# A streaming encoder layer: GpSimd's arithmetic ahead of the MLP moved to two other engines, two prefix jobs instead of three, earlier x loads

**Trace summary.** How to read it: one execution, slowest core, us unless ns; L and a number is a source line. 1 busy time by engine, 2 the same in 40 slices (tenths; PEclk the granted TensorE clock), 3 DMA queues, 4 the chain that set the end, 5 groups by cost and what they waited for, 6 DMA issues and landing times.

```text
span 1000.0 us, 13737 instructions; the slowest of 8 cores (993.9 to 1000.1 us)
## 1 busy us (share of the span) xinstructions
PE 850.9 (85%) x4580; PEld 454.7 (45%) x4580; DVE 470.3 (47%) x679; ACT 427.5 (43%) x665; POOL 192.5 (19%) x145
## 2 busy tenths in 40 slices
PE   1855499379799679996899989999899997999995
PEld 0422245134355347553455545555455553555552
DVE  6577728145513643675322573136642456325213
ACT  2656463255444565674223632146330572324201
POOL 0354235050300501432100150002200132001100
PEclk9877799789899989998899989999899998999998
DMA  8875276948593588868624594446925479256251
GB/s 235 180 194 76 70 118 86 186 95 143 84 175 86 100 167 182 242 223 197 229 101 159 190 276 155 158 155 187 294 96 170 164 199 277 98 168 195 71 189 72
DMA packets 64418, 161.03 MB, mean 161 GB/s; under 512 B 15968, under 2 KB 49248, under 8 KB 52064
## 3 DMA queue, kind: packets, MB, share of 16 engines
q1 hardware_dynamic: 56688, 137.66, 44.4%
q0 software_dynamic: 7664, 22.51, 16.8%
HBM read 161.00 MB, written 34.25 MB: 195 GB/s over the span
## 4 chain that ended last, share of the span: by engine, by line
PE 68%; DVE 11%; DMA 7%; ACT 5%; issue 5%; SPq 1%; POOL 1%; DVEq 0%; ACTq 0%; POOLq 0%
PE ps L646 22%; PE ps L627 17%; PE ps L401 9%; PE ps L523 5%; DVE ti L1083 4%; DMA xall<-xT 4%; PE ps L468 3%; PE ps L458 3%; PE ps L419 3%; PE ps L387 3%; DMA r<-w_in_a 2%; PE ps L438 2%; DVE ti L1076 1%; DMA yc_spill<-r 1%; DVE hn L1164 1%
## 5 line engine op out<-in xcount | busy, mean ns | idle before, releaser
L646 PE MATMUL ps<-r 128*128 128x428 bf16 (+1 forms) x1280 | 240.4, 348 | 27.4 <-DVE r L1342 14.2
L627 PE MATMUL ps<-hn,r 128*128 128x428 bf16 (+1 forms) x1280 | 233.9, 342 | 1.3 <-ACT hn L844 1.2
L646 PEld LDWEIGHTS ps<-r 128*128 128x128 bf16 x1280 | 126.0, 99 | 138.6 <-issue 37.2
L627 PEld LDWEIGHTS ps<-hn,r 128*128 128x128 bf16 x1280 | 124.6, 98 | 105.7 <-issue 3.3
L988 ACT ACTIVATE r<-ps 128x428 f32<-128x428 f32 (+1 forms) x160 | 81.7, 520 | 133.1 <-PE ps L627 104.5
L1342 DVE TENSOR_TENSOR r<-r 128x428 bf16<-128x428 f32 (+1 forms) x120 | 87.1, 738 | 98.5 <-ACT r L988 98.3
L1519 POOL TENSOR_TENSOR r<-r 128x428 bf16<-128x428 f32 (+1 forms) x40 | 44.0, 1100 | 433.5 <-ACT r L988 433.5
L401 PE MATMUL ps<-hn,r 128*128 128x428 bf16 (+2 forms) x480 | 96.5, 357 | 0.6 <-DVE r L1153 0.3
L401 PEld LDWEIGHTS ps<-hn,r 128*128 128x128 bf16 x480 | 48.6, 102 | 45.7 <-issue 10.8
L1223 DVE TENSOR_TENSOR ps<-ps,rsH 128x428 f32<-128x428 f32 (+1 forms) x24 | 14.4, 602 | 108.0 <-PE ps L646 97.3
L387 PE MATMUL ps<-xall,onesM 128*128 128x428 bf16 (+3 forms) x112 | 29.2, 417 | 37.7 <-DVE xall L1039 18.8
(11 more groups left out here) (137 smaller groups left out, 995.4 us busy)
## 6 DMA issues: line engine op xcount, KB each, us to landing
r<-wdn_b SPq DMA_DIRECT2D x40, 1024.0 KB, 5.2
r<-wup_b SPq DMA_DIRECT2D x36, 1024.0 KB, 6.2
xall<-xT SPq DMA_DIRECT2D x8, 1712.0 KB, 17.5
wdn_b<-w_dn POOLq DMA_DIRECT2D x8, 1024.0 KB, 17.5
r<-w_in_b SPq DMA_DIRECT2D x8, 768.0 KB, 25.1
yT<-xall SPq DMA_DIRECT2D x3, 1712.0 KB, 13.5
wup_b<-w_up POOLq DMA_DIRECT2D x4, 1024.0 KB, 15.7
r<-w_up POOLq DMA_DIRECT2D x4, 1024.0 KB, 13.3
```

Of the source, the lines that this page charges most:

```text
L627: ins = e.matmul(b[:, :n], lhsT=wu[U % 4][:, k, mi * 128:(mi + 1) * 128], rhs=hn[:, k, :n], start=(k == 0), stop=(k == 7))
L646: ins = e.matmul(b[:, :n], lhsT=wd[(U + 2) % 3][:, k, :], rhs=hT[:, k, :n], start=(k == 0), stop=(k == 31))
```

**Old kernel.**

| stretch, us | PE busy | VectorE | ScalarE | GpSimd | granted PE clock | DMA share |
|---|---|---|---|---|---|---|
| 0-60 | 27.29 | 38.38 | 25.55 | 21.17 | 0.93 | 0.91 |
| 60-110 | 29.18 | 33.79 | 34.97 | 14.65 | 0.81 | 0.44 |
| 110-160 | 39.11 | 24.55 | 23.63 | 22.14 | 0.83 | 0.50 |
| 160-200 | 24.35 | 18.37 | 10.98 | 6.70 | 0.85 | 0.95 |
| 200-240 | 33.39 | 23.32 | 19.38 | 13.31 | 0.85 | 0.62 |
| 240-280 | 33.09 | 17.05 | 22.17 | 7.96 | 0.91 | 0.64 |
| 280-320 | 40.00 | 10.16 | 17.71 | 1.23 | 1.00 | 0.54 |
| 320-360 | 32.02 | 20.63 | 27.01 | 13.67 | 0.87 | 0.64 |
| 360-400 | 32.73 | 18.21 | 22.47 | 3.77 | 0.91 | 0.74 |
| 400-425 | 23.76 | 17.35 | 16.50 | 12.39 | 1.00 | 0.81 |
| 425-1000 | 534.09 | 248.76 | 207.11 | 76.42 | 0.96 | 0.54 |
| whole span | 850.9 | 470.3 | 427.5 | 192.5 | 0.934 | |

**Computes.**

```python
hn = _rmsnorm(x, norm_mix)
xr, gate, glu_v, glu_g = split(hn @ w_in, 4)             # 1024 -> 4 x 512
xr_c, new_conv = _causal_dwconv(xr, conv_state, rnn_conv_w, rnn_conv_b)      # 4 taps
# RG-LRU: r, i = sigmoid(gates(xr_c)); a = exp(-8 r softplus(-lam))
#         h_t = a_t h_{t-1} + sqrt(1 - a^2) i xr_c
y_rnn = hr * gelu(gate)
v = glu_v * sigmoid(glu_g)
vc, new_dw = _causal_dwconv(v, dw_state, dw_w, dw_b)                          # 31 taps
y_conv = silu(_layernorm(vc, ln_conv_g, ln_conv_b))
mix = concat([_rmsnorm(y_rnn, out_norm_rnn), _rmsnorm(y_conv, out_norm_conv)])
x = x + mix @ w_out
hm = _rmsnorm(x, norm_mlp)
x = x + jnp.square(relu(hm @ w_up)) @ w_down             # 1024 -> 4096 -> 1024
# then a final RMSNorm
```

**Patch.** The core of the diff. GpSimd keeps the DMA issues and, in the MLP, every fourth square; the fold of the weights, the build of `Wph`, the squares of a, the tails of the 4-tap convolution and the layernorm's subtraction go to VectorE and ScalarE, as do the square of a and the copy into `mix` in the MLP. `EARLY` is 2: job 2 runs merged with chunk 0, and so on, and job 5 with the 31-tap convolution. The GLU product `V` is stored as pairs of frames, so that the right operand of `turn` has a step of two elements instead of four. In the MLP VectorE's squares read one factor from PSUM. The weight casts wait for the projection matmuls, and `xall` loads 2, 3 and 4 stand ahead of spills.

```diff
-EARLY = 3
+EARLY = 2
...
-        V = view(87040, [4, 460], BF16)
+        V = view(87040, [8, 230], BF16)
...
-                        ins = e.matmul(b[:, :n].rearrange("p (a b) -> p a b", a=4), lhsT=turn_w(i, q), rhs=V[:, :, q:n:4], start=(q == 0), stop=(q == 3))
+                        ins = e.matmul(b[:, :n].rearrange("p (a b) -> p a b", a=4), lhsT=turn_w(i, q), rhs=V[:, q // 2:8:2, q % 2:n // 2:2], start=(q == 0), stop=(q == 3))
...
-            gates(0)
-            e.wait_ge(d_xp[1], 16)
-            stat_p(1)
-            xr_p(1)
-            for r in (1, 2):
+            for r in range(EARLY):
                 conv4(r)
+                if r == 0:
+                    e.wait_ge(d_wg, 16)
                 gates(r)
+                if r == 0:
+                    e.wait_ge(d_xp[1], 16)
                 stat_p(r + 1)
                 xr_p(r + 1)
-            stat_h(0)
-            e.wait_ge(v_tw, 1)
             for i in range(3):
                 r = i + EARLY
                 conv4(r)
                 if i == 0:
-                    e.wait_ge(a_wb, 2)
-                    e.wait_ge(v_wb, 2)
-                    e.wait_ge(g_wb, 4)
+                    stat_h(0)
+                    stat_p(3)
+                    xr_p(3)
+                    e.wait_ge(a_wb, 4)
+                    e.wait_ge(v_wb, 4)
+                    e.wait_ge(v_tw, 1)
                 glu_h(i)
                 gates(r)
+                gate_h(i)
+                turn(i)
+                stat_h(i + 1)
                 if i == 0:
                     stat_p(4)
-                gate_h(i)
-                stat_h(i + 1)
-                turn(i)
+                    xr_p(4)
                 xr_h(i)
-                if i == 0:
-                    xr_p(4)
+            conv4(5)
             dwconv(0, range(0, 4))
             ln_tiles(0, [0, 1])
             glu_h(3)
+            gates(5)
             ln_tiles(0, [2, 3])
             dwconv(0, range(4, 8))
             ln_tiles(0, [4, 5])
             gate_h(3)
-            stat_h(4)
             turn(3)
             ln_tiles(0, [6, 7])
             dwconv(0, range(8, 12))
+            stat_h(4)
...
+                for j in range(4):
+                    conv_bias(r + 1, j)
+                fold_wb(r)
+                fold_wb(4 + r)
+                if r == 0:
+                    e.wait_ge(d_taps, 16)
+                    e.activation(out=taps, in_=taps, func=AF.Copy, scale=0.5).then_inc(a_taps, 1)
+            tables(SET_LN)
+            square_h(0)
+            rstd_h(0)
+            rstd_p(3)
...
+            def square_a(r, h):
+                n = job_n(r)
+                k = 4 // job_parts(r)
+                e.wait_ge(a_exp, 4 * r + k * h + k)
+                e.tensor_tensor(out=mb[:, k * h:k * h + k, :n], in0=ta[:, k * h:k * h + k, :n], in1=ta[:, k * h:k * h + k, :n], op=ALU.mult).then_inc(v_a2, 1)
...
+            def build_wph(g0, g1):
+                for g in range(g0, g1):
+                    if g == 0:
+                        e.wait_ge(a_taps, 1)
+                    m = 4 * SHIFTS
+                    e.tensor_tensor(out=Wph[:, g * SHIFTS:(g + 1) * SHIFTS, :].rearrange("p a (b c) -> p (a b) c", b=4),
+                                    in0=ident[:, 128:160].unsqueeze(1).broadcast_to([128, m, 32]),
+                                    in1=taps[:, g * m:(g + 1) * m].unsqueeze(2).broadcast_to([128, m, 32]), op=ALU.mult).then_inc(v_wph, 1)
 
...
-                    ins = e.scalar_tensor_tensor(out=V[:, j, s:s + n], in0=tg[j % 2][:, o:o + n], scalar=1.0, in1=b[:, o:o + n],
-                                                 op0=ALU.add, op1=ALU.mult)
+                    for h in range(2):
+                        ins = e.scalar_tensor_tensor(out=V[:, 2 * j + h, s // 2:(s + n) // 2].rearrange("p (s b) -> p s b", b=2),
+                                                     in0=tg[j % 2][:, o:o + n].rearrange("p (s h b) -> p h s b", h=2, b=2)[:, h], scalar=1.0,
+                                                     in1=b[:, o:o + n].rearrange("p (s h b) -> p h s b", h=2, b=2)[:, h], op0=ALU.add, op1=ALU.mult)
                 ins.then_inc(v_glu, 1)
...
+            def ln_sub(S, b):
+                n = SUP[S][1]
+                e.wait_ge(a_mean, S + 1)
+                vb = vcS[S][:, 4 * b:4 * b + 4, :]
+                e.tensor_tensor(out=vb, in0=vb, in1=over_k(mean_t, n, 4), op=ALU.subtract).then_inc(v_sub, 1)
...
+            def mix_c(c):
+                w = MCH[c][1] // 4
+                e.wait_ge(d_lyc, 64 * c if c < NM - 1 else 64 * NM)
+                e.wait_ge(p_out, 8 * c)
+                e.tensor_copy(out=mix[:, 4:8, :4 * w].rearrange("p j (s q) -> p j q s", q=4),
+                              in_=ycl[:, :, :w].rearrange("p (j q) s -> p j q s", j=4)).then_inc(v_mxc, 1)
...
             xr_p(0)
+            for j in range(4):
+                conv_cast(0, j)
+            tail_x(0)
             for r in range(EARLY):
-                for j in range(4):
-                    conv_cast(r, j)
                 square_p(r + 1)
                 gate_u(r)
+                square_a(r, 0)
+                square_a(r, 1)
                 xr_p(r + 1)
-                if r == 2:
-                    norm_h(0)
+                gate_b(r, 0)
+                scan(r, 0)
+                for j in range(4):
+                    conv_cast(r + 1, j)
+                tail_x(r + 1)
+                gate_b(r, 1)
+                scan(r, 2)
+                if r == 1:
+                    fold_wb(2)
+                    fold_wb(6)
+            square_p(3)
+            norm_h(0)
+            fold_wb(3)
+            fold_wb(7)
+            xr_p(3)
+            for i in range(3):
+                r = i + EARLY
+                if i > 0:
+                    for j in range(4):
+                        conv_cast(r, j)
+                    tail_x(r)
+                for j in range(4):
+                    glu(i, j)
+                gate_u(r)
+                turn_copy(i, 2)
+                turn_copy(i, 3)
+                if i == 0:
+                    square_p(4)
+                    xr_p(4)
+                xr_h(i)
+                norm_h(i + 1)
+                for h in range(2):
+                    square_a(r, h)
                 for h in range(2):
                     gate_b(r, h)
                     scan(r, 2 * h)
-            fold_wb(2)
-            fold_wb(3)
...
                         e.wait_ge(a_relu, F + 1)
-                        e.tensor_tensor(out=hT[:, f, :n], in0=t_relu[F % 3][:, :n], in1=t_relu[F % 3][:, :n], op=ALU.mult).then_inc(v_h2, 1)
+                        e.tensor_tensor(out=hT[:, f, :n], in0=bank_of("up", F)[:, :n], in1=t_relu[F % 3][:, :n], op=ALU.mult).then_inc(v_h2, 1)
                     if 5 <= f <= 8 and more:
                         conv_cast(r, f - 5)
+                    if f == 9 and more:
+                        tail_x(r)
...
+                    if f == 22 and more:
+                        square_a(r, 0)
...
                     if f == 31 and more:
                         y_rnn(c + 1)
+                        mix_c(c + 1)
...
             cast_weights(1)
-            fold_wb(5)
-            square_a(2)
-            tail_x(3)
-            build_wph(0, 4)
             e.wait_ge(d_x[0], 32)
-            for i in range(3):
-                r = i + EARLY
-                cast_weights(2)
-                build_wph(4 + 4 * i, 6 + 4 * i)
-                square_a(r)
-                build_wph(6 + 4 * i, 8 + 4 * i)
+            for i in range(4):
+                e.wait_ge(p_glu, 8 * i + 8)
                 cast_weights(1)
-                tail_x(r + 1)
-            cast_weights(2)
-            ln_sub(0)
+                e.wait_ge(p_gate, 4 * i + 4)
+                cast_weights(1)
+                if i < 3:
+                    e.wait_ge(p_xrh, 4 * i + 4)
+                    cast_weights(1)
             e.wait_ge(p_glu, 8 * NM)
             for k in range(2):
...
-                    if f == 23 and more:
-                        square_a(c + 6)
-                    if f == 27 and more:
-                        mix_c(c + 1)
-                if c + 7 < NR - 1:
-                    tail_x(c + 7)
...
                     e.wait_ge(v_hn, 4)
                     load_xh(1)
-                if i == 1:
                     e.wait_ge(p_xrp, 4 * NP)
                     e.wait_ge(v_sqp, NP)
                     load_xh(2)
+                if i == 1:
                     e.wait_ge(v_hn, 8)
                     load_xh(3)
+                if i == 2:
                     load_xr(0)
                 if i == 3:
                     e.wait_ge(v_hn, 16)
                     load_xh(4)
                     load_xr(1)
-                    load_gg(0)
                 e.wait_ge(a_gelu, 4 * i + 4)
                 spill(gg_d, gg, i, d_sgg)
+                if i == 3:
+                    load_gg(0)
                 e.wait_ge(v_xrh, 4 * i + 4)
                 spill(xr_d, xrs, i, d_sxr)
```

(135 more changed lines are left out.)

179 lines of the change are left out of this document (67 added, 112 removed).

**Outcome.** Run time went down by 2.8%.

The kernel after took 983.11 us in the median of four executions, the kernel before 1010.16 us on the same chip. The ratio is 0.972, with a 95% interval of 0.9683 to 0.9756: 28 us less. (One of the four executions met a disturbed die, at 1080 us; it is left out of the ratio.) The profiled execution took 981.9 us, its slowest core spans 980.4 us; the profiled execution of before, 1002.77 us, lay 7 us under its median, so the two traces differ by 19.7 us of span and not by 28. 44 us had been forecast.

A forecast was written before the change was run, and what follows sets the result against it. Ahead of the MLP nothing was taken as full, TensorE waiting on short chains; afterwards TensorE nearly the bound, with one large hole. Gains of 60 us less 16 given back made 44 net: 965 us, range 936 to 996.

The forecast's parts named there:

- 31 net ahead of it: Ahead of the MLP: gains of 12 (folds), 15 (square of x), 12 (gate matmuls), 8 (pairs), less 16 us given back.
- The copy into `mix`: End of the first chunk's MLP: the 13.1 us wait for GpSimd's last square goes, 13 us gained.
- The work given to VectorE: Ahead of the MLP: some 55 us move to VectorE, partly inside the recurrence's chain and convolution stage; 16 us lost.
- It has room (222 busy of 425 us): First 425 us: VectorE, busy 222 us, can take some 55 us of GpSimd's work, though some falls inside chains.
- One prefix job fewer ahead of the chunks: Unmerged prefix jobs: the gate matmuls' 24.7 us of waits lose about half with the third job merged, 12 us gained.
- earlier weight folds: Ahead of the MLP: the 13.8 us wait for VectorE's late folds goes nearly whole, ScalarE taking four; 12 us gained.
- earlier x loads: Ahead of the MLP: the wait for ScalarE's square of x goes when loads lead and casts are spaced, 15 us gained.
- The GLU product in pairs of frames: Turn matmuls, 565 ns against 354 plain: pairs may give back half the difference, on 80 matmuls 8 us.
- worst case of 1015 us: VectorE's longer program delays merged chunks, 10 us in each of five stages, and pairs change nothing; slower in all 0.07.

**Why the prediction came near with its terms off.**

The time lies in the range and the direction was right, but that was in part luck: 13 us had been forecast as the gain in the MLP and 31 net ahead of it; measured were 29 us for the copy in the MLP and 3 us for all the rest. The two errors hid each other.

- **The copy into `mix`: 13 us forecast, 29 us measured.** The copy of the convolution branch into `mix`, the input of the output projection, went from GpSimd, where it stood ahead of the last square of a chunk, to VectorE, behind it. Only the wait of the first chunk was counted. With nothing but this copy moved, the kernel took 0.971 of its time. Besides the 13.1 us, where GpSimd's last square stood behind a copy that waited for a reload, the same copy held instructions of VectorE for some 3.6 us at the end of three more chunks, which gave waits of TensorE of 4.7, 4.6 and 5.3 us; and behind each of the four waits TensorE ran at a lower granted clock (0.73, 0.58, 0.62 and 0.68 over the next 5 to 6 us), in all 7.7 us more of matmul time. **This copy is the main cause of the measured gain**; the rest of the change without it gives 0.9971.
- **The work given to VectorE: 16 us forecast as a loss, at least 22 measured for one part of it.** With only the builds of `Wph`, the weights of the 31-tap convolution, back on GpSimd the kernel took 956 us, 0.9506 of before. The step that failed was "It has room (222 busy of 425 us)": the room was there on the average, and the prediction did say that some of the work falls inside the chains, but the sixteen builds stood as blocks of six, six and four (7.7, 7.7 and 5.2 us) ahead of the casts and the product that TensorE needs next, and VectorE runs in order. TensorE waited 7.7, 7.7 and 9.2 us behind these blocks.
- **One prefix job fewer ahead of the chunks, earlier weight folds, earlier x loads: 39 us forecast** (12, 12 and 15). TensorE's waits for the gate casts fell from 24.7 to 2.2 us and those for the folds, 13.8 us, went; those for ScalarE's square of x fell only from 19.1 to 14.6. Chunk 0's first turn matmul starts at 115.8 us instead of 145.1. But a lead of 29 us there was 1 us at the first up matmul of the MLP. Gains ahead of the MLP were counted as if nothing behind them could spend them. That the early x load would take away the wait for the square was wrong: with the loads late again the kernel took 0.974 of before, no different, and the waits were 14.6 us as well.
- **The GLU product in pairs of frames: 8 us forecast, some 7 us measured** (0.979 with the product in fours again). The turn matmul itself gained more than was said, all of the difference, 562 to 357 ns, 15 us in all; TensorE's busy time fell only by 7 us, since other matmuls then ran at a lower granted clock.
- **A wait that the forecast missed:** the branch's output lies in the statistics buffer and is spilled later, so ScalarE's square of chunk 0 waits until the spill has left; TensorE waits 6.6 us for it. With the spill issued first the wait is 2.5 us and the time not measurably different.

Summed: 29 us from the copy; ahead of the MLP gains of some 25 to 30 us spent again by VectorE's blocks, for with the builds on GpSimd the first up matmul starts 28 us earlier; 28 us in all. The ratios of the two parts, 0.971 and 0.997, multiply to 0.968, and the whole took 0.972; the intervals overlap, so this may be noise. That the 6.6 us wait shows where the 13 us wait no longer covers it is argued only.

The forecast's worst case of 1015 us does not follow from its own terms: without the pairs 52 us of gain are left, and 10 us lost in each of five stages make 1008 us.

**What to carry to other kernels.**

An engine's idle share says nothing about where a new piece of work may stand in its program: put it behind what the critical engine waits for next, or on the engine that waits for nobody, even if it is slower there. Before moving all of a helper engine's work, look for the one instruction of it that others wait for. Here one copy of 4 us, four times a launch, held 29 us. The other work taken from GpSimd was some 114 us (193.4 less 63.0 busy on the slowest cores, less four copies; the 192.5 in the row of the whole span is another core's), and together with the shorter prefix, the pairs and the earlier loads its move brought 3 us. Mark the time of one fixed instruction (here the first up matmul) in both traces before explaining a gain: it shows at once in which half it lies.

**What the runs showed of the hardware.**

- A GpSimd copy between two SBUF tiles (128x1712 bf16, 4.0 us) held a VectorE copy of two columns for 3.97 us (0.17 alone), a VectorE product with both inputs in SBUF for 4.19 us (0.60 alone) and a scan of 64 columns for 3.79 (0.32 alone). Of the 120 squares on VectorE that read one input from PSUM none took more than 0.61 us, with GpSimd's copy in the run or without, and one that ran beside a square of GpSimd took 0.60; with both inputs in SBUF the longest took 4.19 us.
- A matmul whose right operand steps by four bf16 elements took 562 ns, one that steps by two 357 ns, and a plain one 354 in the mean. These durations overlap; sixteen in a row took 6.32 us at eight bytes a step and 3.31 at four. The Trainium skill ("SBUF — State Buffer", section "Door 1: The DMA port swizzle", the note on cachelines) says that two accesses to a 16-byte line are enough for full bandwidth, so eight-byte steps should cost nothing. The measurement differs and decides.
- TensorE's granted clock over a stretch of 116 us of dense matmuls was 1.00 (2.4 GHz throughout) where its longest wait was 1.8 us, and 0.97 where one of 4.6 to 5.3 us lay in it. In the 6 us behind such a wait it was 0.58 to 0.68, so most of that time at 1.2 GHz, and in the 6 us after those 1.00 again. The waits cost about a third more than their length here: 21.9 us of waits less came with 7.7 us less of matmul time.
- One build of `Wph` (128x1152, bf16 from f32) took 1.28 us on VectorE in a row of six and 2.13 us on GpSimd.
